# Loading an expert's gate and up weights in two halves of K tiles, each with its own wait

## The chip, the cores and the metric

The kernel runs on one core of one Trainium2 chip. The metric is the device time of one execution in microseconds (us). Five engines work side by side and meet at semaphores: TensorE (PE: matmuls and transposes), VectorE (DVE), ScalarE (ACT), GpSimd (POOL) and SyncE (SP), which here does almost nothing but issue DMAs. Sixteen DMA engines carry the transfers of all queues; a DMA counts as landed when all sixteen have added one to its semaphore.

## The reference, cut to what matters

One layer of a streaming encoder on 512 tokens of width 1024 (all float32): a mixer (Mamba-2 and windowed attention, merged), then a mixture of experts. Only the experts matter here:

```python
N_EXPERTS = 64; TOP_K = 6; EXPERT_FF = 256        # D_MODEL = 1024, SEQ = 512
out = (jax.nn.silu(n @ s_gate) * (n @ s_up)) @ s_down            # shared expert
for e in range(N_EXPERTS):
    hid = jax.nn.silu(n @ e_gate[e]) * (n @ e_up[e])             # 1024 -> 256, twice
    out = out + (hid @ e_down[e]) * combine[:, e:e + 1]          # 256 -> 1024
```

`combine` is zero but for the six experts that each token is routed to. Each expert has three float32 matrices of 1 MB (gate, up, down), so the 64 experts are 192 MB of weights, each used once.

## The kernel before

After the mixer and the routing, the kernel knows for each expert the list of its tokens. It then works through **units**. A unit is either one expert with up to 128 tokens (a single) or two experts with up to 64 tokens each (a pair); a pair puts one expert in each half of the 128 columns. There are 36 units in a fixed order (`UNITS`, four of whose experts are known at build time, 0 to 3), and then one turn of a loop of `LAST` = 6 pairs: 42 units in this run.

For a unit, POOL gathers its token rows from DRAM with an indirect DMA (L675), PE transposes them (`turn_in`, L1783), ACT and DVE scale them into `xsT`, PE multiplies them by gate and up in eight K tiles (`gate_up`, L1795), ACT and DVE make the hidden rows, PE transposes those (`hidden_T`, L1810) and multiplies by down (`down`, L1803), DVE scales the result (L1331) and POOL scatters the rows to DRAM (L688). PE runs these interleaved: gate and up of unit n, `turn_in` of n+1, `down` of n-1, `hidden_T` of n.

**The weights.** Six slots in SBUF each hold the gate and up (`gu(s)`, 2 MB) and the down (`dn(s)`, 1 MB) of one expert. SP fills them: `load_gu` (L460 to L462) issues one DMA for gate and one for up, both on the semaphore `gu_in[s]`, `load_dn` (L465) one DMA on `dn_in[s]`. Each of these DMAs moves 1 MB: 128 partitions of 8 KB, which lie together in DRAM too (a partition holds K rows 8p to 8p+7, hence `"e (p k) f -> e p k f"`). SP refills a slot's gate and up once the unit that used them has been multiplied (`gu_ready`, L489 and L505), and its down one unit later (`ey_ready`). All of SP's DMAs go through one queue, in the order of issue. PE waits for both DMAs of each of the unit's experts ahead of the first K tile:

```python
for r in UNITS[un]:
    pe.wait_ge(gu_in[SLOT[r]], 32 * NTH[r])     # L1857: gate and up of the whole expert
...
gate_up(un % 2, [SLOT[r] for r in UNITS[un]])   # L1862: K tiles 0 to 7
```

**The tail.** When all units are done, SP loads the six rows of each token back (L522, twelve DMAs of 1 MB into the slots), PE and DVE add them up, and the result is normalised and stored. These loads wait for nothing but their own semaphores, among them `early_in[0]` to `early_in[7]`, which served the first stage of the kernel (32 counts each) and stand idle between.

Of the kernel before, what the change touches and what calls it, by code (L numbers as in the profile page):

```python
# [15 lines left out]
T = SEQ // P  # L16
KC = D // P
# [32 lines left out]
RING = 4  # L50

HALF = P // 2
SLOTS = 6
# [3 lines left out]
LAST = 6  # L57
# [11 lines left out]
def plan():  # L69

    ranks = {"F": iter(range(FIXED)), "S": iter(range(FIXED, SINGLES)), "P": iter(range(SINGLES, SEQ0))}
    units = [[next(ranks[kind]) for _ in range(1 + (kind == "P"))] for kind in KINDS]
    used = [r for unit in units for r in unit] + list(range(SEQ0, NE))
    loads = list(range(FIXED)) + [r for r in used if r >= FIXED]
    slot, nth, refill = {}, {}, [[] for _ in units]
    for i, r in enumerate(loads):
        slot[r] = i if i < SLOTS else slot[used[i - SLOTS]]  # L80
        nth[r] = 1 + sum(slot[q] == slot[r] for q in loads[:i])
        if i >= SLOTS and r < SEQ0:
            refill[[used[i - SLOTS] in unit for unit in units].index(True)].append(r)
    return units, slot, nth, refill, loads[FIXED:SLOTS]


UNITS, SLOT, NTH, REFILL, FIRST = plan()


def hybrid_ssd_swa_moe_adaln_block(nc, a):  # L90
# [9 lines left out]
    blocks = [(w_in, OFF_XBC + WB * i) for i in range(XBC // WB)]  # L100
# [26 lines left out]
    OUTER = 6  # L127
    PARTS = [slice(0, 1), slice(1, 3), slice(3, KC)]
    NLATE = 4 * KC
    LATE_ORDER = (1, 2, 0, 3)  # L130
    LATE_AT = ((0, 2), (1, 0), (1, 2), (2, 0))

    w_gate = a["exp_w_gate"][0].rearrange("e (p k) f -> e p k f", k=KC)
    w_up = a["exp_w_up"][0].rearrange("e (p k) f -> e p k f", k=KC)
# [7 lines left out]
    with ExitStack() as ctx:  # L142
# [3 lines left out]
        def sem(name):  # L146
            return ctx.enter_context(nc.semaphore(name))
# [119 lines left out]
        def gu(s):  # L267
            return gu_lo[:, s - 2, :, :, :] if s in (2, 3) else gu_hi[:, s if s < 2 else s - 2, :, :, :]
# [42 lines left out]
        w_slot = [sem(f"w_slot{i}") for i in range(RING)]  # L311
        x_in = [sem(f"x_in{t}") for t in range(T)]
        vec_in, rows_in, c_in = sem("vec_in"), sem("rows_in"), sem("c_in")
        early_in = [sem(f"early_in{i}") for i in range(KC)]
# [42 lines left out]
            sem("sy_read"))  # L357
        list0_in, list0_ready = sem("list0_in"), sem("list0_ready")
        gu_in = [sem(f"gu_in{s}") for s in range(SLOTS)]
        dn_in = [sem(f"dn_in{s}") for s in range(SLOTS)]  # L360
        meta_done, upper_done = sem("meta_done"), sem("upper_done")
        gathered = [sem(f"gathered{b}") for b in range(2)]
# [26 lines left out]

        def rows_in_part(t, part):  # L390

            return (x_in[t], 48 if t == 0 else 32) if part == 2 else (early_in[2 * t + part], 48)

        def entry(half, v):
            rows = slice(HALF * half, HALF * half + HALF)
# [7 lines left out]
        def _(sp):  # L403
# [53 lines left out]
            def which(src, e):  # L457
                return src[e] if isinstance(e, int) else src[bass.ds(e, 1)].rearrange("o p k f -> (o p) k f")

            def load_gu(s, e):  # L460
                sp.dma_start(gu(s)[:, 0, :, :], which(w_gate, e)).then_inc(gu_in[s], 16)  # L461
                sp.dma_start(gu(s)[:, 1, :, :], which(w_up, e)).then_inc(gu_in[s], 16)  # L462

            def load_dn(s, e):
                sp.dma_start(dn(s)[:, :, :], which(w_down, e)).then_inc(dn_in[s], 16)  # L465
# [32 lines left out]
            with sp.Fori(0, count) as j:  # L498
                for m in range(LAST):
                    ids = [sp.value_load(table[0:1, bass.ds(j * (2 * LAST) + (2 * m + i), 1)], min_val=0,  # L500
                                         max_val=EMPTY) & (NE - 1) for i in range(2)]
                    slots = [SLOT[SEQ0 + 2 * m + i] for i in range(2)]
# [26 lines left out]
        def _(pool):  # L529
# [70 lines left out]
            pool.wait_ge(uT_ready, T)  # L600
            for n in range(NLATE):
                if n >= 4:
# [136 lines left out]
        def _(act):  # L739
# [119 lines left out]
            for i in range(D // WB):  # L859
# [6 lines left out]
                if i == 1:  # L866

                    act.wait_ge(late_used, NLATE)
                    act.dma_start(h[:, :, :], x_v).then_inc(x_in[0], 16)
# [69 lines left out]
        def _(dve):  # L939
# [170 lines left out]
            def late_step(m):  # L1110
                s, k = m // KC, m % KC
                dve.wait_ge(late_in[m % 4], 16 * (m // 4 + 1))
                if k == 0:
                    dve.tensor_scalar(late_acc[:, s, :], h[:, m % 4, :], silc[:, 0:1], None, ALU.mult).then_inc(late_used, 1)
                else:
                    dve.wait_ge(late_used, m)
                    dve.scalar_tensor_tensor(out=late_acc[:, s, :], in0=h[:, m % 4, :], scalar=silc[:, k:k + 1],
                                             in1=late_acc[:, s, :], op0=ALU.mult, op1=ALU.add).then_inc(late_used, 1)

            scores(0)  # L1120
            for c in range(NCH):
# [3 lines left out]
                for m in range(2 * c, 2 * c + 2):  # L1125
                    late_step(m)
            for m in range(2 * NCH, NLATE):
                late_step(m)
            diagonal = work[:, 4 * SEQ:4 * SEQ + D]

            def late_out(n):

                s = LATE_ORDER[n]
                dve.wait_ge(late_ready, n + 1)
# [22 lines left out]
            for i in range(D // WB):  # L1157
# [13 lines left out]
                if (i, 2) in LATE_AT:  # L1171
                    late_out(LATE_AT.index((i, 2)))
            dve.wait_ge(late_read, len(LATE_ORDER))
            dve.wait_ge(x_in[0], 32)
# [248 lines left out]
        def _(pe):  # L1423
# [227 lines left out]
            def late_sum(n):  # L1651

                pe.wait_ge(late_used, NLATE)
                if n >= 1:
                    pe.wait_ge(late_read, n)
                for half in range(2):
                    ins = pe.matmul(ps[:, 3 + 4 * half, :], ones[:, :],
                                    late_acc[:, LATE_ORDER[n], BANK * half:BANK * half + BANK], start=True, stop=True)
                ins.then_inc(late_ready, 1)
# [19 lines left out]
            pe.wait_ge(merged_done, KC)  # L1679
            pe.wait_ge(late_read, len(LATE_ORDER))  # L1680

# [98 lines left out]
            def turn_in(b, landed):  # L1780
                pe.wait_ge(gathered[b], landed)
                for k in range(KC):
                    ins = pe.transpose(ps[:, k // 4, P * (k % 4):P * (k % 4) + P],  # L1783
                                       xs[:, b, :].rearrange("p (f k) -> p k f", k=KC)[:, k, :], ident[:, :])
                ins.then_inc(exT_ready, 1)

            def parts(slots):

                return [(slice(0, P), slots[0])] if len(slots) == 1 else \
                    [(slice(HALF * i, HALF * i + HALF), s) for i, s in enumerate(slots)]  # L1790

            def gate_up(b, slots):
                for k in range(KC):
                    for rows, s in parts(slots):
                        ins = pe.matmul(ps[rows, 2 + b, :], xsT[:, b, k, rows], gu(s)[:, :, k, :],  # L1795
                                        start=(k == 0), stop=(k == KC - 1))
                ins.then_inc(gu_ready, 1)
# [9 lines left out]
            def hidden_T(ready):  # L1807
                pe.wait_ge(hid_done, ready)
                for jj in range(2):
                    ins = pe.transpose(ps[:, 4, P * jj:P * jj + P], hid[:, :].rearrange("p (f j) -> p j f", j=2)[:, jj, :],  # L1810
                                       ident[:, :])
                ins.then_inc(ht_ready, 1)
# [42 lines left out]
            for un in range(BEFORE):  # L1855
                for r in UNITS[un]:
                    pe.wait_ge(gu_in[SLOT[r]], 32 * NTH[r])  # L1857
                pe.wait_ge(exT_act, un + 1)
                pe.wait_ge(exT_dve, un + 1)
                if un >= 2:  # L1860
                    pe.wait_ge(hid_done, un - 1)
                gate_up(un % 2, [SLOT[r] for r in UNITS[un]])  # L1862
                turn_in((un + 1) % 2, 16 * ((un + 1) // 2 + 1))
                if un >= 1:
                    pe.wait_ge(hT_done, un)
                    if un >= 2:
                        pe.wait_ge(ey_dve, un - 1)
                    else:
                        pe.wait_ge(sy_read, T)
                    for r in UNITS[un - 1]:  # L1870
                        pe.wait_ge(dn_in[SLOT[r]], 16 * NTH[r])
                    down([SLOT[r] for r in UNITS[un - 1]])
                hidden_T(un + 1)
            pairs = [[SEQ0 + 2 * m + i for i in range(2)] for m in range(LAST)]
            previous = [UNITS[BEFORE - 1]] + pairs[:LAST - 1]
            count = load_turns(pe)
            with pe.Fori(0, count) as j:
                for m in range(LAST):
                    at = j * LAST + (BEFORE + m)
                    for r in pairs[m]:  # L1880
                        pe.wait_ge(gu_in[SLOT[r]], j * (32 * 2 * LAST // SLOTS) + 32 * NTH[r])
                    pe.wait_ge(exT_act, at + 1)
                    pe.wait_ge(exT_dve, at + 1)
                    pe.wait_ge(hid_done, at - 1)
                    gate_up(m % 2, [SLOT[r] for r in pairs[m]])
                    turn_in((m + 1) % 2, j * (16 * LAST // 2) + 16 * ((BEFORE + m + 1) // 2 + 1))
                    pe.wait_ge(hT_done, at)
                    pe.wait_ge(ey_dve, at - 1)
                    for r in previous[m]:
                        pe.wait_ge(dn_in[SLOT[r]], j * (16 * 2 * LAST // SLOTS) + 16 * NTH[r])  # L1890
                    down([SLOT[r] for r in previous[m]])
                    hidden_T(at + 1)
# [43 lines left out]
```

## Time and profile before

| | us |
|---|---|
| median of three runs | 1293.59 (1291.52 to 1294.53) |
| the profiled execution | 1292.14 |
| its span, first to last instruction | 1290.4 |

| engine | busy, share of the span |
|---|---|
| PE matmuls | 1187.4 us, 92% |
| DVE | 480.3 us, 37% |
| ACT | 246.4 us, 19% |
| POOL | 196.2 us, 15% |

All times below are of the profiled execution, in us from its first instruction. The first unit begins at 689, the last gate and up end at 1229, and the tail runs from 1244 to 1290. A DMA "packet" is one contiguous piece, here one partition's share of a DMA. A DMA share is the packets' time over the time of 16 engines; two packets of one engine can overlap a little in the records, so that it can come out above 1.

### The profile page before, as it was taken

The page shows a single profiled execution, that of the slowest core. Times are in us where ns is not written, and L with a number is a line of the kernel's source. Part 1 is how long each engine was busy: PE and PEld are TensorE (multiplying, and loading weights), DVE is VectorE, ACT ScalarE, POOL GpSimd, SP SyncE. Part 2 cuts the span into 40 slices and gives each one's busy share as a digit, 9 for nine tenths or more (in the row PEclk, how much of TensorE's full clock was granted, in tenths as well). Part 3 has the DMA queues.
Part 4 walks back from the last instruction along what each step waited for, and adds up shares of the span by engine and source line. Part 5 has one row for each costly group of instructions (what it writes and reads, how often), then busy time and mean ns, then how long its engine had stood idle before and what let it go on. Part 6 is the DMA issues. An engine that isn't in the chain of part 4 may idle for free. (4 is left out here: it accounts for less than half of the span.)

```text
span 1290.4 us, 13395 instructions
## 1 busy us (share of the span) xinstructions
PE 1187.4 (92%) x4803; PEld 611.3 (47%) x4803; DVE 480.3 (37%) x994; ACT 246.4 (19%) x611; POOL 196.2 (15%) x320
## 2 busy tenths in 40 slices
PE   4999999998999999999999999999989999967866
PEld 2535864555554444458854444444434444423322
DVE  4686035655566211104764222233222322212225
ACT  2141122233441000001121111112111211111101
POOL 5000021111002000010351212221212121211100
PEclk9999999999999999999999999999999999988988
DMA  9742242213449232337256999999999999999647
GB/s 300 192 131 65 66 137 93 90 42 131 131 131 307 84 130 66 96 104 315 93 204 265 346 421 421 423 423 421 413 409 410 395 400 403 377 388 421 268 189 289
DMA packets 108105, 322.28 MB, mean 250 GB/s; under 512 B 14500, under 2 KB 67832, under 8 KB 81032
## 3 DMA queue, kind: packets, MB, share of 16 engines
q1 hardware_dynamic: 87824, 269.37, 54.6%
q0 software_dynamic: 18688, 47.30, 10.4%
q10 hardware_dynamic: 1528, 4.77, 1.0%
q8 instruction: 38, 0.62, 0.2%
q14 instruction: 27, 0.22, 0.0%
HBM read 314.49 MB, written 26.82 MB: 264 GB/s over the span
## 5 line engine op out<-in xcount | busy, mean ns | idle before, releaser
L1795 PE MATMUL ps<-gu_hi,xsT 128*64 128x512 f32 (+1 forms) x704 | 241.8, 614 | 30.1 <-DMA gu_hi<-in_exp_w_up_dram 11.6
L1795 PE MATMUL ps<-gu_lo,xsT 128*64 128x512 f32 (+1 forms) x320 | 145.8, 609 | 9.8 <-issue 6.0
L1795 PEld LDWEIGHTS ps<-gu_hi,xsT 128*64 128x64 f32 (+1 forms) x704 | 84.6, 155 | 140.2 <-issue 138.6
L1335 DVE SCALAR_TENSOR_TENSOR hid<-ps,wgt,gated 128x256 f32<-128x256 f32 x42 | 20.3, 484 | 306.9 <-ACT gated L913 306.9
L1803 PE MATMUL ps<-dn_hi,hidT 128*64 128x512 f32 (+1 forms) x352 | 119.9, 597 | 1.3 <-DVE hn L1331 1.1
L1442 PE MATMUL ps<-n1T,ring 128*128 128x512 f32 x256 | 111.9, 593 | 0.0
L1672 PE MATMUL ps<-n1T,ring 128*128 128x512 f32 x256 | 110.9, 592 | 0.7 <-ACT attT L857 0.7
L688 POOL DMA_INDIRECT expert_rows<-hn,meta x42 | 41.9, 998 | 412.8 <-DVE hn L1331 371.0
L1331 DVE TENSOR_TENSOR hn<-ps,g_row 128x1024 f32<-128x1024 f32 x42 | 51.4, 1225 | 95.2 <-PE ps L1803 95.2
L913 ACT ACTIVATE gated<-ps 128x256 f32<-128x256 f32 x42 | 16.1, 384 | 333.2 <-PE ps L1795 333.2
L1795 PEld LDWEIGHTS ps<-gu_lo,xsT 128*64 128x64 f32 (+1 forms) x320 | 51.1, 165 | 60.3 <-issue 59.8
L1672 PEld LDWEIGHTS ps<-n1T,ring 128*128 128x128 f32 x256 | 48.6, 190 | 61.6 <-issue 60.7
L1442 PEld LDWEIGHTS ps<-n1T,ring 128*128 128x128 f32 x256 | 48.1, 190 | 58.7 <-issue 58.7
L1803 PE MATMUL ps<-dn_lo,hidT 128*64 128x512 f32 (+1 forms) x160 | 72.5, 595 | 0.2 <-DMA dn_hi<-in_exp_w_down_dram 0.2
L1450 PE MATMUL ps<-ring,n1T 128*128 128x256 f32 x320 | 70.9, 382 | 0.0
L903 ACT ACTIVATE xsT<-ps,mod 128x128 f32<-128x128 f32 x172 | 64.8, 457 | 28.4 <-PE ps L1783 28.4
L1450 PEld LDWEIGHTS ps<-ring,n1T 128*128 128x128 f32 x320 | 61.0, 192 | 9.3 <-issue 1.2
L1803 PEld LDWEIGHTS ps<-dn_hi,hidT 128*64 128x64 f32 (+1 forms) x352 | 38.9, 150 | 48.1 <-issue 46.3
L1325 DVE TENSOR_SCALAR xsT<-ps,mod 128x128 f32<-128x128 f32 x172 | 58.8, 404 | 7.1 <-PE ps L1783 7.1
L1635 PE MATMUL ps<-xbcT,ring 128*128 128x512 f32 x128 | 58.4, 599 | 0.0
L1687 PE MATMUL ps<-ring,raw 128*128 128x256 f32 x256 | 56.6, 380 | 1.7 <-DVE work L1167 1.7
L1783 PEld LDWEIGHTS ps<-ident,hn 128*128 128x128 f32 x344 | 42.9, 191 | 31.1 <-issue 27.5
(331 smaller groups left out, 1341.6 us busy)
## 6 DMA issues: line engine op xcount, KB each, us to landing
gu_hi<-in_exp_w_gate_dram SPq DMA_DIRECT2D x44, 1024.0 KB
gu_hi<-in_exp_w_up_dram SPq DMA_DIRECT2D x44, 1024.0 KB
dn_hi<-in_exp_w_down_dram SPq DMA_DIRECT2D x44, 1024.0 KB, 29.2
ring<-in_w_in_dram SPq DMA_DIRECT2D x21, 1024.0 KB, 5.5
gu_lo<-in_exp_w_gate_dram SPq DMA_DIRECT2D x20, 1024.0 KB
gu_lo<-in_exp_w_up_dram SPq DMA_DIRECT2D x20, 1024.0 KB
dn_lo<-in_exp_w_down_dram SPq DMA_DIRECT2D x20, 1024.0 KB
h<-in_ada_w_dram POOLq DMA_DIRECT2D x32, 512.0 KB, 4.8
```

Of the source, the lines that this page charges most:

```text
L688: pool.indirect_dma_start(out=rows_d[:, :], out_offset=bass.IndirectOffsetOnAxis(ap=meta[:, c, 1:2], axis=0), in_=ys[:, b, :], in_offset=N ...
L903: ins = act.activation(xsT[:, b, k, :], ps[:, 0, P * k:P * k + P], ACT.Identity, bias=B2[:, k:k + 1], scale=A2[:, k:k + 1])
L1325: ins = dve.tensor_scalar(xsT[:, b, k, :], ps[:, 1, P * (k - 4):P * (k - 4) + P], A2[:, k:k + 1], B2[:, k:k + 1], ALU.mult, ALU.add)
L1331: dve.tensor_tensor(ys[:, b, :], flat(ps[:, 5:7, :]), g2_row[:, :], ALU.mult).then_inc(ey_dve, 1)
L1442: ins = pe.matmul(bank, w[:, k, lo:lo + P], n1T[:, k, :], start=(k == 0), stop=(k == KC - 1))
L1450: ins = pe.matmul(bank[:, 0:WB], n1T[:, k, P * t:P * t + P], w[:, k, :], start=(k == 0), stop=(k == KC - 1))
L1635: ins = pe.matmul(ps[:, 1, :], w[:, k, P * (m % 2):P * (m % 2) + P], uT[:, k, :], start=(k == 0), stop=(k == KC - 1))
L1672: ins = pe.matmul(ps[:, 4 * jj + b, :], w[:, k, P * jj:P * jj + P], src[:, k, :], start=(k == 0), stop=(k == KC - 1))
L1687: ins = pe.matmul(ps[:, 2 * (t % 2) + b // 2, WB * (b % 2):WB * (b % 2) + WB], mergedT[:, k, P * t:P * t + P], w[:, k, :], start=(k == 0), ...
L1783: ins = pe.transpose(ps[:, k // 4, P * (k % 4):P * (k % 4) + P], xs[:, b, :].rearrange("p (f k) -> p k f", k=KC)[:, k, :], ident[:, :])
L1795: ins = pe.matmul(ps[rows, 2 + b, :], xsT[:, b, k, rows], gu(s)[:, :, k, :], start=(k == 0), stop=(k == KC - 1))
L1803: ins = pe.matmul(ps[rows, 5 + half, :], hidT[:, jj, rows], dn(s)[:, jj, BANK * half:BANK * half + BANK], start=(jj == 0), stop=(jj == 1))
```

## The change

`load_gu` issues four DMAs instead of two: gate and up of K tiles 0 to 3 on `gu_in[s]`, then gate and up of K tiles 4 to 7 on a second semaphore of the slot. PE waits for the first pair ahead of K tile 0 as before (the counts stay 32 per expert) and for the second ahead of K tile 4. The second semaphore is `early_in[s]`, which already stands at 32, so the tail's loads move to other semaphores.

```diff
+    HALVES = (slice(0, KC // 2), slice(KC // 2, KC))
@@
+        rows_of = early_in[SLOTS:] + [sem(f"rows_of{t}") for t in range(KC - SLOTS, T)]
@@
         def rows_in_part(t, part):
-            return (x_in[t], 48 if t == 0 else 32) if part == 2 else (early_in[2 * t + part], 48)
+            if part == 0:
+                return rows_of[t], 48 if t < KC - SLOTS else 16
+            if part == 1:
+                last = len(blocks) - 1 - (len(blocks) - 1 - t) % RING
+                return w_slot[t], 16 * (last // RING + (1 if t == RING - 1 else OUTER // 2)) + 16
+            return x_in[t], 48 if t == 0 else 32
+
+        def rest_in(s, loads):
+            return early_in[s], loads + 32
@@
             def load_gu(s, e):
-                sp.dma_start(gu(s)[:, 0, :, :], which(w_gate, e)).then_inc(gu_in[s], 16)
-                sp.dma_start(gu(s)[:, 1, :, :], which(w_up, e)).then_inc(gu_in[s], 16)
+                for ks, landed in zip(HALVES, (gu_in[s], early_in[s])):
+                    sp.dma_start(gu(s)[:, 0, ks, :], which(w_gate, e)[:, ks, :]).then_inc(landed, 16)
+                    sp.dma_start(gu(s)[:, 1, ks, :], which(w_up, e)[:, ks, :]).then_inc(landed, 16)
@@
-            def gate_up(b, slots):
+            def gate_up(b, slots, loads):
                 for k in range(KC):
+                    if k == KC // 2:
+                        for s, seen in zip(slots, loads):
+                            pe.wait_ge(*rest_in(s, seen))
                     for rows, s in parts(slots):
@@
-                gate_up(un % 2, [SLOT[r] for r in UNITS[un]])
+                gate_up(un % 2, [SLOT[r] for r in UNITS[un]], [32 * NTH[r] for r in UNITS[un]])
@@
-                    gate_up(m % 2, [SLOT[r] for r in pairs[m]])
+                    gate_up(m % 2, [SLOT[r] for r in pairs[m]],
+                            [j * (32 * 2 * LAST // SLOTS) + 32 * NTH[r] for r in pairs[m]])
```

## Rows read from the trace of the kernel before

**Rows 1.** The page: DMA busy tenths, GB/s, in 40 slices.

```profile
DMA  9742242213449232337256999999999999999647
GB/s 300 192 131 65 66 137 93 90 42 131 131 131 307 84 130 66 96 104 315 93 204 265 346 421 421 423 423 421 413 409 410 395 400 403 377 388 421 268 189 289
```

**Rows 2.** Windows: stretch, length, engines busy, clock, DMA share, GB/s.

```profile
core 0: us, PE busy (x) PEld busy (x) DVE busy (x) ACT busy (x) POOL busy (x), PEclk, DMA share, GB/s
750.00:800.00 50.00, 50.00 (x202) 21.37 (x199) 13.34 (x34) 9.10 (x24) 10.90 (x20) 1.00 1.02 421
...
1000.00:1050.00 50.00, 48.16 (x169) 22.53 (x166) 13.16 (x32) 9.10 (x24) 9.46 (x16) 1.00 1.00 399
...
706.00:1226.00 520.00, 478.21 (x1842) 210.16 (x1844) 131.61 (x320) 90.93 (x240) 96.02 (x162) 0.98 0.98 395
...
1206.00:1226.00 20.00, 16.79 (x74) 6.51 (x72) 3.30 (x8) 2.27 (x6) 3.65 (x7) 0.91 0.43 176
```

**Rows 3.** Waits of PE, 706 to 1245: total us, times, longest.

```profile
PE ps L1795 <- issue: 15.8, 7, 2.9
PE ps L1795 <- DMA gu_hi<-in_exp_w_up_dram: 15.2, 5, 8.6
PE ps L1795 <- DMA gu_lo<-in_exp_w_up_dram: 7.7, 3, 4.3
```

**Rows 4.** Timeline of PE, 1132 to 1243: start, us, what, [idle before it].

```profile
1140.67 9.40 PE L1795 MATMUL ps<-gu_hi,xsT 128*64 128x512 f32 x32 [8.63 <-DMA gu_hi<-in_exp_w_up_dram]
...
1173.11 1.08 PE L1795 MATMUL ps<-gu_hi,xsT 128*64 128x512 f32 x1 [4.31 <-DMA gu_lo<-in_exp_w_up_dram]
...
1205.33 0.61 PE L1795 MATMUL ps<-gu_lo,xsT 128*64 128x512 f32 x1 [2.20 <-DMA gu_hi<-in_exp_w_up_dram]
...
1220.74 1.08 PE L1795 MATMUL ps<-gu_hi,xsT 128*64 128x512 f32 x1 [3.21 <-DMA gu_lo<-in_exp_w_up_dram]
```

**Rows 5.** Chain that ended last, 1131 to 1250: start, us, what.

```profile
1192.40 28.00 DMA gu_lo<-in_exp_w_up_dram
...
1220.74 8.62 PE ps L1795 x32
...
1243.93 5.00 DMA gu_hi<-expert_rows
```

**Rows 6.** The view of line 465, the loads of down.

```profile
DMA to landing us min/median/max: 20.1/29.2/34.1
```

**Rows 7.** DMA view, 706 to 1226: queue, packets, MB, share; then issues.

```profile
q1 hardware_dynamic: 24768, 180.37, 85.2%
q0 software_dynamic: 11744, 24.67, 12.7%
...
gu_hi<-in_exp_w_gate_dram SPq DMA_DIRECT2D x39, 1024.0 KB
...
gu_lo<-in_exp_w_gate_dram SPq DMA_DIRECT2D x18, 1024.0 KB
```

**Rows 8.** DMA view, 1249 to 1274 (the tail's loads, packets of 8 KB).

```profile
q1 hardware_dynamic: 1464, 10.68, 101.5%
```

**Rows 9.** DMA view, 56 to 60 (a load in packets of 4 KB).

```profile
q1 hardware_dynamic: 190, 0.65, 39.7%
```

**Rows 10.** DMA view, 238 to 243 (a load in packets of 1 KB).

```profile
q1 hardware_dynamic: 514, 0.51, 29.1%
```

**Rows 11.** Timeline of SP, 891 to 905: start, us that the issue took, what.

```profile
894.33 0.33 SPq L461 DMA_DIRECT2D gu_lo<-in_exp_w_gate_dram  x1
894.75 8.16 SPq L462 DMA_DIRECT2D gu_lo<-in_exp_w_up_dram  x1
```

**Rows 12.** Timeline of PE, 680 to 760: the second unit.

```profile
698.83 7.09 PE L1795 MATMUL ps<-gu_hi,xsT 128*64 128x512 f32 x32 [1.19 <-ACT xsT L903]
```

**Rows 13.** Timeline, 1243 to 1290: DVE takes the third and the twelfth load.

```profile
1253.88 1.23 DVE L1412 TENSOR_TENSOR dn_hi<-dn_hi 128x1024 f32<-128x1024 f32 x1 [13.36 <-DMA dn_hi<-expert_rows]
...
1276.37 1.23 DVE L1412 TENSOR_TENSOR dn_lo<-dn_lo 128x1024 f32<-128x1024 f32 x1 [1.02 <-DMA dn_lo<-expert_rows]
```

## The prediction

> **What bounds the kernel now.** I read the page's slices first. From slice 23 on (706 us) the DMA row stands at 9 and the rate at 421 to 423 GB/s, later at 377 to 410 [rows 1]. The windows say it with more digits: the DMA share is 1.02 at 421 GB/s between 750 and 800, 1.00 at 399 between 1000 and 1050, and 0.98 over the whole stretch from 706 to 1226 [rows 2]. PE is busy too (478 of 520 us), so both are candidates. Which wait ends last decides. PE's waits ahead of gate and up come to 15.8 + 15.2 + 7.7 = 38.7 us in 15 stalls [rows 3]. Eight of them are put down to an up weight; the seven "issue" ones stand ahead of gate_up of a pair, where nothing but its own loads is awaited, and I count them as loads as well. They come late, when the stock of loaded experts is used up: 8.63, 4.31, 2.20 and 3.21 us are among the last [rows 4]. The chain ends the same way: an up load is issued at 1192.40, lands 28.00 us later at 1220.40, the last gate_up starts at 1220.74 and takes 8.62 us, and the tail follows [rows 5]. Every down load whose landing is known took 20.1 to 34.1 us from issue to landing [rows 6], against 5.00 us for a load into an idle queue [rows 5]. So the queue never runs dry between 706 and the last issue, and its slowest engine works without a break until then.
>
> One more thing must be seen. The last 20 us before the final landing have a DMA share of only 0.43 [rows 2]: most engines are done and one or a few still work. A load has landed only when its last engine has, so the slowest engine sets the time, and idle time on the others is no reserve. Gathers and scatters go row by row over the same engines, and lists that fill a slot only in part can load them unevenly; that would be a lasting unevenness.
>
> **The bytes do not change, the packets do.** The DMA view of this stretch has 24768 packets with 180.37 MB on SP's queue [rows 7]. At 8192 B that is some 22016 data packets, 128 for each of 172 DMAs, and 16 small ones per DMA for the semaphore: 57 gates (39 + 18 [rows 7]), 57 ups and 58 downs. After the change each gate or up is two DMAs of 128 packets of 4 KB. Per engine: 57 x 2 x 8 = 912 packets of 8 KB become 1824 of 4 KB, and 114 semaphore packets are added.
>
> Prices. 8 KB: a share of 101.5% of 16 engines in 25 us is 406 us; the 1464 packets are 1304 of data and 160 small, so about 310 ns each [rows 8]. 4 KB: 39.7% of 4 us x 16 is 25.4 us for 158 of data and 32 small, so 159 ns [rows 9]. 1 KB: 29.1% of 5 us x 16 is 23.3 us for 498 and 16 small, so 46.5 ns [rows 10]. The line through the last two has 37.5 ns per KB and 9 ns at zero, which is what a small packet costs, and 9 + 8 x 37.5 = 309 fits the first. A packet thus costs 9 ns beside its bytes. Two of 4 KB are 318 against 310:
> - middle: 912 x 8 ns = 7.3 us and 114 x 9 ns = 1.0 us, so 8.3 us on each engine.
> - low: the share of 101.5% shows that neighbours overlap, 0.015 x 400 us over 1464 packets = 4 ns each. Then (912 + 114) x 5 ns = 5.1 us.
> - high: in the crowded stretch a packet of 8 KB costs 321 ns (85.2% of 8320 us, less 25 us of small ones, over 22016) and one of 4 KB on POOL's queue 167 ns (12.7%, less 51, over about 6020) [rows 7]. 912 x (334 - 321) = 11.9, with the small ones 12.9 us.
> I take 7.5, nearer to the clean rows, as the slowest engine has the least company at the end.
>
> **The head start.** At the last pair the order becomes: four halves of the first expert, then low gate, low up, high gate, high up of the second. PE can begin when the low halves of both have landed, that is two DMAs of 512 KB before the end: 2 x (8 x 159 + 9) = 2.56 us. The first half of gate_up takes 8.62 / 2 = 4.3 us there (3.5 at full clock, from 7.09 [rows 12]), longer than 2.56, so the second wait is met when PE reaches it. Gain 2.5 us; with a gather between the halves it could be 2.9, and 2.2 if the stopped PE takes up again as late as it does now (1220.40 to 1220.74). Behind the added wait stand K tiles 4 to 7, then turn_in of the next unit, down of the last one and hidden_T; ACT's gate (L913) and DVE wait for them. All of that is 2.5 us earlier, once.
> In each earlier stall the same head start only moves the stall: PE is ready 2.5 us sooner for the next load, which lands when the engine has delivered it. Slots come free 2.5 us sooner too, so SP can issue sooner, into a queue that holds 20 us of work [rows 6]; that delivers nothing sooner.
>
> **What costs nothing.** The added waits of PE (one or two per unit): where they are met, PE's rows touch, as across the waits that stand between its steps now; without that cover it is the 0.34 us of restart, for the few units that stop. SP's issues: two more per expert at 0.33 us each [rows 11] with some 0.1 around, 1.7 us per pair, and the downs behind them are issued that much later, hidden by the 20 us of queue; uncovered it would be 1.7 us once at the end. The gates and ups of the first seven experts are issued before 706 and are not in the count; the second unit waits for ACT's xsT and not for a load [rows 12], so they have time to spare. The tail's loads change only the semaphore that they count on: nothing, and if the counts were wrong it would show as a different order of PE's and DVE's rows there.
>
> **The sum.** 1292.1 + 7.5 - 2.5 = 1297.1 against the profiled execution, +5.0 us. The median of the runs is 1293.6, 1.5 above that execution, so I forecast 1298.6, rounded to 1298.5. By the bounds: 5.1 - 2.9 = +2.2 (1295.8) and 12.9 - 2.2 = +10.7 (1304.3).
>
> **A rule that speaks against the change.** Twelve loads of 1 MB are queued at the tail; the third is used from 1253.88 and the twelfth from 1276.37 [rows 13], 2.50 us per load, which is what 8 packets of 310 ns take. The fixed part of a load (5.00 - 2.5 = 2.5 us [rows 5]) is paid once and not per load. The Trainium skill, "DMA: Bandwidth & Descriptors", section "Bandwidth", asks to batch DMAs to 1 MiB or more, and its section "Anatomy of one DMA" fits 2.0 us plus bytes over 436 GB/s to each DMA of GpSimd's path. Estimated by that page, gate and up of an expert would go from 2 x 4.4 to 4 x 3.2 us, some 4 us more per expert; that no load here pays it while others are queued is what the rows say. It is rival E.
>
> **The rivals.**
> A, the forecast: 60%.
> B, faster, PE is the bound after all. If the engines had room for the packets and the stalls were only lateness of each single load, every stall would shrink by up to 2.5 us for good. The 15 stalls of 38.7 us lose all but what exceeds 2.5 (6.1 + 1.8 + 0.7 of the longest), about 30 us: 1264. For it: PE is busy 478 of 520 us [rows 2] and SP waits for slots that PE frees. Against: a DMA share of 0.98, and 20 us of queue behind every load. 12%.
> C, no change: the low price of the packets and a head start that counts at the end in full, or a slowest engine that is less hindered because the others have less queued ahead. +2.6 or less, down to -2.6: 1291 to 1296. 13%.
> D, slower than forecast, the queue holds fewer bytes. SP's issue takes 0.33 us when there is room and 8.16 us when there is none [rows 11]. If room is counted in packets or in DMAs, a queue of the same number of places holds 3 MB in five DMAs where it held 3 MB in three: 60% of the bytes. Fast engines can then run less far ahead of the slowest. If the slowest is always the same one it costs nothing; if they take turns, the rate falls. It fell from 421 to 399 GB/s as the stock shrank [rows 2]; a third of such a step, 1.8% of the 326 us after 900, is 6 us on top of the forecast: 1303 to 1312. 12%.
> E, the fixed cost per DMA is paid: 114 x 2.5 us = 285 us, 1580. 1%.
> F, the change does not do what it says: the half tile is not seen as one piece, and the packets become 1 KB. 912 x (8 x 46.5 - 310) = 57 us: 1350. 2%.
>
> **How the numbers follow.** A measurement of this kernel can tell about 0.2%, 2.6 us, from no change. Of A, most lies above +2.6 (a price of 5.1 to 5.3 us is its only part below): 0.53 slower, 0.07 same. With B 0.12 faster; C 0.13 same; D, E and F 0.15 slower: faster 0.12, same 0.20, slower 0.68. The range leaves out B, E and F and the upper end of D, some 0.2 together, and reaches through most of C: 1293 to 1306. A's own range is 1295.8 to 1304.3, or about 1297 to 1306 against the median.
>
> **What would show it.** Right: gate and up appear as 512 KB DMAs, the packets of SP's queue rise by about 16400 in the same stretch at the same MB, the DMA share stays near 0.98 and the last up lands some 7.5 us later, after which gate_up ends some 5 us later than 1229.4. The stalls of PE ahead of K tile 0 get shorter, none stands ahead of K tile 4, and their sum stays near 39 + 5 us. D would show as more SP time in issues, and a lower rate with no more packets to explain it. The prediction is wrong if the last landing does not move: then the engines had room, and B is the case.

## The result, and the profile after

| | us |
|---|---|
| before, median of seven runs | 1293.63 (1291.52 to 1294.55) |
| changed, median of seven runs | 1298.06 (1296.61 to 1300.49) |
| ratio | 1.0038, 95% interval 1.0026 to 1.0050 |
| the profiled executions | 1292.14 and 1296.61, spans 1290.4 and 1294.9 |

The changed kernel is 0.38% slower, 4.9 us with an interval of 3.4 to 6.5; the forecast was 5.0 us, 1298.5.

The page of the changed kernel, granted clock, DMA and GB/s in 40 slices, and SP's queue over the whole span:

```profile
PEclk9999999999999999999999999999999989988978
DMA  9742242213449232237257999999999999999846
GB/s 300 191 130 65 66 143 86 85 46 131 130 133 312 76 130 65 97 112 303 89 203 270 352 416 417 419 412 405 406 391 397 387 385 381 399 394 407 346 195 285
...
q1 hardware_dynamic: 106256, 269.38, 55.5%
```

The first three saturated slices stand at 416 to 419 GB/s where they stood at 421 to 423 [rows 1], and one slice near the end (the 38th) has filled up, 346 for 268: the stream lasts longer. The windows and the DMA view of the same stretch as before, changed kernel:

```profile
750.00:800.00 50.00, 50.00 (x200) 21.45 (x198) 13.16 (x32) 9.08 (x24) 10.64 (x19) 1.00 1.02 418
...
1000.00:1050.00 50.00, 47.33 (x174) 21.44 (x171) 13.16 (x32) 9.08 (x24) 10.41 (x18) 1.00 0.98 382
...
706.00:1226.00 520.00, 481.11 (x1830) 209.46 (x1826) 131.60 (x320) 90.76 (x240) 93.63 (x158) 0.96 1.00 394
```

```profile
DMA packets 52693, 205.10 MB, mean 394 GB/s; under 512 B 10073, under 2 KB 10073, under 8 KB 45279
## 3 DMA queue, kind: packets, MB, share of 16 engines
q1 hardware_dynamic: 41134, 180.00, 87.5%
...
gu_hi<-in_exp_w_gate_dram SPq DMA_DIRECT2D x78, 512.0 KB, 11.7
```

SP's queue has 41134 - 24768 = 16366 packets more [rows 7] for the same 180 MB, and its share went from 85.2% to 87.5%: 2.3% of 520 us is 12 us more of the mean engine's time on record, and the whole share from 0.98 to 1.00 [rows 2]. The end of the stream did not move by that much (below). The last 20 us before the last landing of a weight, here that of a down load at 1234, show why the two can differ:

```profile
1214.00:1234.00 20.00, 18.19 (x87) 7.43 (x84) 3.35 (x9) 2.65 (x7) 2.36 (x4) 0.98 0.59 234
```

The share is 0.59 where it was 0.43 in the last 20 us of the kernel before, 1206 to 1226 [rows 2]: the faster engines finish nearer to the slowest, and it is the slowest that sets the end.

The chain that ended last, at its end, and the loads of down, changed kernel:

```profile
1208.18 17.89 DMA gu_lo<-in_exp_w_up_dram
1226.07 0.34 issue
1226.41 7.09 PE ps L1811 x32
1233.50 1.09 PE ps L1796 x8
```

```profile
DMA to landing us min/median/max: 4.8/20.5/25.4
```

The last low up lands at 1226.07 and the last gate_up begins at 1226.41, 5.7 us later than in the kernel before [rows 5]. The high up behind it lands at 1228.53 by the last of the sixteen counts on its semaphore in the trace: 8.1 us later than the last up of before, and 2.46 us after the low one, which is the head start of this pair. Gate_up ends at 1233.50, 4.1 us later than 1229.36, because this time it ran at full clock (7.09 us against 8.62). That belongs to the execution and not to the change, as a second profile of the same kernel shows below; over the whole stretch the granted clock is lower, a mean of 0.96 against 0.98 [rows 2].

PE's waits from 706 on, changed kernel:

```profile
PE ps L1811 <- DMA gu_hi<-in_exp_w_up_dram: 16.1, 6, 7.7
PE ps L1819 <- DMA dn_hi<-in_exp_w_down_dram: 11.9, 4, 4.6
...
PE ps L1811 <- DMA gu_lo<-in_exp_w_up_dram: 5.9, 2, 4.1
PE ps L1811 <- issue: 3.6, 3, 2.9
PE ps L1819 <- DMA dn_lo<-in_exp_w_down_dram: 1.8, 2, 1.0
```

Ahead of gate and up PE waits 25.6 us instead of 38.7 [rows 3]. But it now waits 13.7 us for down weights (L1819 is the old L1803), for which it waited 0.2 us in one stall before. Together 39.3 us.

### The profile page after: what moved, and what is told of

Same layout as the page of the kernel before. It is cut to its first block, busy times and chain, and to the rows that moved or that the text cites. A ratio compares the mean times of both kernels' runs of the same rounds, so it can differ in the third digit from the quotient of the medians.

```text
span 1294.9 us, 13726 instructions
## 1 busy us (share of the span) xinstructions
PE 1193.0 (92%) x4803; PEld 612.5 (47%) x4803; DVE 480.4 (37%) x994; ACT 246.1 (19%) x611; POOL 196.2 (15%) x320
## 4 chain that ended last, share of the span: by engine, by line
PE 59%; SPq 25%; DMA 6%; DVE 5%; issue 3%; ACT 1%; POOL 0%; POOLq 0%; DVEq 0%
PE ps L1685 13%; SPq L475 10%; PE ps L1455 7%; SPq L474 7%; PE ps L1811 7%; SPq L478 5%; PE ps L1463 4%; PE ps L1700 4%; PE ps L1819 4%; PE ps L1648 2%; PE ps L1494 2%; PE ps L1755 2%; PE ps L1926 2%; DMA dn_hi<-in_exp_w_down_dram 2%; DMA dn_lo<-in_exp_w_down_dram 2%
## 5 line engine op out<-in xcount | busy, mean ns | idle before, releaser
L1819 PE MATMUL ps<-dn_hi,hidT 128*64 128x512 f32 (+1 forms) x352 | 125.4, 623 | 9.4 <-DMA dn_hi<-in_exp_w_down_dram 7.3
L1819 PE MATMUL ps<-dn_lo,hidT 128*64 128x512 f32 (+1 forms) x160 | 75.1, 614 | 5.4 <-DMA dn_hi<-in_exp_w_down_dram 4.6
L1819 PEld LDWEIGHTS ps<-dn_hi,hidT 128*64 128x64 f32 (+1 forms) x352 | 40.1, 156 | 58.4 <-issue 56.8
## 6 DMA issues: line engine op xcount, KB each, us to landing
gu_hi<-in_exp_w_gate_dram SPq DMA_DIRECT2D x88, 512.0 KB, 13.7
dn_hi<-in_exp_w_down_dram SPq DMA_DIRECT2D x44, 1024.0 KB, 20.5
```

The source lines that it names most:

```text
L1819: ins = pe.matmul(ps[rows, 5 + half, :], hidT[:, jj, rows], dn(s)[:, jj, BANK * half:BANK * half + BANK], start=(jj == 0), stop=(jj == 1))
```

## The experiments

Theory P is the one of the forecast: the DMA stream sets the end, each added packet costs 5 to 9 ns of the slowest engine, and the head start is worth 2.5 us, once, at the end. The texts on record name the rivals: H (the head start is worth much more), N (it is worth nothing), M (the price is one per DMA and not per packet) and B (PE sets the pace).

| kernel | ratio to before | 95% interval | us |
|---|---|---|---|
| changed (first, again) | 1.0038, 1.0045 | 1.0026 to 1.0050, 1.0031 to 1.0059 | +4.9, +5.8 |
| changed, waits for all (first, again) | 1.0072, 1.0059 | 1.0058 to 1.0086, 1.0045 to 1.0072 | +9.3, +7.6 |
| 4 KB packets, two DMAs | 1.0044 | 1.0029 to 1.0060 | +5.7 |
| 2 KB packets, two DMAs | 1.0137 | 1.0123 to 1.0152 | +17.7 |
| cut by halves of the partitions | 1.3375 | 1.3327 to 1.3423 | +436 |
| cut by even and odd partitions | 1.0009 | 0.9997 to 1.0021 | +1.2 |
| PE 10 us late | 1.0013 | 1.0004 to 1.0022 | +1.7 |
| halves for the last pair | 0.9982 | 0.9971 to 0.9993 | -2.3 |
| lows first for the last pair | 0.9965 | 0.9951 to 0.9979 | -4.5 |
| lows first for the last two pairs | 0.9970 | 0.9959 to 0.9981 | -3.9 |

(The last column is the ratio less one times 1293.)

**The loads of the change without its head start.** All four halves are awaited ahead of K tile 0.

```diff
-                    if k == KC // 2:
+                    if k == 0:
                         for s, seen in zip(slots, loads):
                             pe.wait_ge(*rest_in(s, seen))
```

> The changed kernel with its wait for the second halves moved ahead of K tile 0: the four half loads stay, PE's head start is gone. Theory P (the price is that of the added packets, the head start is worth 2.5 us once, at the end): the kernel before +7.0 us, 1300.6, ratio 1.0054, so 2.5 us above the changed kernel. Rival H (the head start helps at every stall, and the loads cost more than was seen): clearly above that, 1305 or more. Rival N (the head start is worth nothing): the same as the changed kernel, 1298.1, ratio 1.0035.

+9.3 us; the profile of this run has the last gate_up at 1228.46, 7.7 us later than in the kernel before. Its waits of PE:

```profile
PE ps L1811 <- DMA gu_hi<-in_exp_w_up_dram: 27.0, 11, 8.6
PE ps L1811 <- DMA gu_lo<-in_exp_w_up_dram: 10.9, 5, 4.0
PE ps L1819 <- DVE hn L1344: 1.1, 1, 1.1
PE ps L1819 <- DMA dn_hi<-in_exp_w_down_dram: 0.4, 1, 0.4
```

Here 37.9 us of the load waits (27.0 + 10.9) stand ahead of gate_up and only 0.4 ahead of down. So the 13.7 us at down in the changed kernel come from the head start: PE arrives sooner at down and finds the down loads, which are queued behind the high halves, still on their way. The size of the head start lay above the forecast (4.4 us between the two first measurements, which were made beside different runs of the kernel before), so both kernels ran once more beside each other, with no edit.

> The changed kernel once more, beside the others on this chip: theory P: ratio 1.0038 as before.

> The changed kernel with its second wait moved ahead of K tile 0, once more, on the same chip as the changed kernel itself. The first time it stood 0.34% above the changed kernel, 4.4 us, between runs of different calls. Theory P: the head start is worth 2.5 us, ratio 1.0057 beside 1.0038. Rival H (it is worth more, since it is used at several stalls): 4.4 us, ratio 1.0072.

This time 1.0059 against 1.0045, 1.8 us. The two estimates, 4.4 and 1.8, each uncertain by some 2.4 us, enclose 2.5; together they are 3.1, uncertain by 1.7. That speaks against rival N. It does not exclude H's 4.4 by itself; the runs with halves for the last pair alone (below) and the 2.46 us between low and high up say more.

The second profile of the changed kernel is of a slower execution (1301.04 us, the slowest of its six). The end of its chain and its waits:

```profile
1212.09 17.86 DMA gu_lo<-in_exp_w_up_dram
1230.29 8.78 PE ps L1811 x32
```

```profile
PE ps L1811 <- DMA gu_hi<-in_exp_w_up_dram: 19.0, 6, 8.0
PE ps L1819 <- DMA dn_hi<-in_exp_w_down_dram: 11.7, 5, 5.0
PE ps L1811 <- issue: 7.9, 5, 2.9
PE ps L1811 <- DMA gu_lo<-in_exp_w_up_dram: 4.3, 2, 2.4
PE ps L1819 <- DMA dn_lo<-in_exp_w_down_dram: 1.5, 2, 1.1
```

Again 13.2 us stand at down. But the stalls sum to 44.4 us here and not 39.3, the last low up lands at 1229.95 and not 1226.07, and the last gate_up takes 8.78 us and not 7.09. One profile of one execution is therefore good for where the time goes, and not for its size to a few us.

**Packets or DMAs.** The slot is laid out with gate and up side by side for each part of K, so that a whole gate is still one DMA, but in two or four pieces per partition. This is the kernel before with that edit (the multiplication, not shown, reads the same `gw`).

```diff
+        SPLIT = 2                       # 4 in the run with 2 KB
+        def gw(s):
+            return gu(s).rearrange("p a k f -> p (a k f)").rearrange("p (h a k f) -> p h a k f", h=SPLIT, a=2, k=KC // SPLIT)
@@
-                sp.dma_start(gu(s)[:, 0, :, :], which(w_gate, e)).then_inc(gu_in[s], 16)
+                sp.dma_start(gw(s)[:, :, 0, :, :], which(w_gate, e).rearrange("p (h k) f -> p h k f", h=SPLIT)).then_inc(gu_in[s], 16)
```

> The kernel before, with gate and up interleaved in the slot by halves of K tiles: still one DMA of 1 MB for gate and one for up, but in 256 packets of 4 KB instead of 128 of 8 KB; PE waits for both as before. Theory P (price per packet): 912 more packets per engine, no more DMAs: +4.6 to +7.3 us, about 1299.5, ratio 1.0046. Rival M (price per DMA: its issue, its semaphore, its place in the queue): no change, 1293.6, ratio 1.000. Places of the queue: if counted in packets, a down load takes some 20 us from issue to landing as in the changed kernel; if counted in DMAs, 29 us as in the kernel before.

> The same with packets of 2 KB: 3 x 912 more packets per engine than the kernel before. Theory P (a fixed price per packet of 5 to 9 ns): three times the step of the 4 KB run, +14 to +25 us, about 1312, ratio 1.014. Rival M (price per DMA): 1293.6. If the smaller room of the queue were what costs, the step would grow faster than the packets: 30 us or more.

+5.7 us for 912 packets more per engine, 6.2 ns each (4.1 to 8.5 by the interval); +17.7 us for 2736 more, 6.5 ns each (5.8 to 7.2 by the interval). Both lie in the forecast's 5 to 9, and the step looks linear: 3.1 times for three times the packets. Rival M (price per DMA) is refuted as the whole account, as no DMA was added.

The room in SP's queue can be read from these runs too, from the time of a down load from issue to landing. With 4 KB packets in two DMAs:

```profile
DMA to landing us min/median/max: 4.7/22.9/25.5
```

and with 2 KB packets:

```profile
DMA to landing us min/median/max: 4.9/17.3/22.1
```

The median is 29.2 in the kernel before [rows 6], 22.9 and 17.3 here with the same number of DMAs. At nearly the same rate a shorter time in the queue means fewer bytes in it. Packets are not all of it, though: counted by packets alone (384, 640 and 1152 for the three matrices of one expert) the estimate from 29.2 would be 17.5 and 9.7. The time grew no faster than the packets did, so this smaller room costs nothing that can be seen.

**More DMAs, the same packets.** Four DMAs of 512 KB per expert, cut by partitions; PE waits for all four.

```diff
-                for ks, landed in zip(HALVES, (gu_in[s], early_in[s])):
-                    sp.dma_start(gu(s)[:, 0, ks, :], which(w_gate, e)[:, ks, :]).then_inc(landed, 16)
+                for ps_, landed in zip((slice(0, HALF), slice(HALF, P)), (gu_in[s], early_in[s])):
+                    sp.dma_start(gu(s)[ps_, 0, :, :], which(w_gate, e)[ps_, :, :]).then_inc(landed, 16)
```

> Four DMAs of 512 KB per expert as in the changed kernel, but cut by partitions: 64 partitions of 8 KB each, so the packets stay at 8 KB and 128 per MB; PE waits for all four ahead of K tile 0. Theory P: only the small semaphore packets are added, 114 per engine at 5 to 9 ns: +0.6 to +1.0 us, 1294.5, ratio 1.0007. Rival M (price per DMA or its place in the queue): as slow as the changed kernel without its head start, 1300.6, ratio 1.0054. A down load's time from issue to landing: near 29 us if places are packets, near 20 us if they are DMAs.

Neither theory had this: 1730 us. The windows of this run from 800 to 1600, and its DMA view from 1000 to 1400:

```profile
800.00:1600.00 800.00, 459.74 (x1468) 195.14 (x1466) 106.75 (x259) 73.17 (x193) 78.21 (x132) 0.78 1.02 218
```

```profile
q1 hardware_dynamic: 11526, 78.14, 90.4%
```

The engines are busy all the time (1.02), but move 218 GB/s, everything together, instead of 395 before [rows 2]. 90.4% of 6400 us over some 9540 packets of 8 KB is about 605 ns each on average, whole downs included, where a packet of 8 KB took 321 before. Packets did not multiply; they slowed down. The run therefore says nothing on the price of a DMA, and the same cut was made so that each DMA reaches all over SBUF (the edit against the run before):

```diff
-                for ps_, landed in zip((slice(0, HALF), slice(HALF, P)), (gu_in[s], early_in[s])):
+                for ps_, landed in zip((slice(0, P, 2), slice(1, P, 2)), (gu_in[s], early_in[s])):
```

> As the run with the loads cut by partitions, but one DMA takes the even partitions and the other the odd ones, so that each DMA reaches all of SBUF's partitions. Packets stay at 8 KB; 114 DMAs more; PE waits for all four. If it was the half of the partitions that made that run slow (its packets took some 575 ns instead of 320), this one is fast again. What then remains over the kernel before is the price of the added DMAs alone: theory P, small packets only: +0.6 to +1.0 us, 1293.6 to 1294.4. From the difference of the two runs with packets of 4 KB (four DMAs 1.0072, two DMAs 1.0044) the price would be 3 to 4 us: ratio 1.0028. Rival M (the whole loss is per DMA): ratio 1.007.

```profile
q1 hardware_dynamic: 26608, 180.41, 85.3%
```

```profile
DMA to landing us min/median/max: 4.9/27.4/31.5
```

+1.2 us (-0.4 to +2.7, so not clear of nothing), with 1840 small packets more in the stretch from 706 to 1226 and the share where it was (85.3% against 85.2% [rows 7]). 114 more DMAs cost about 1 us and take little room in the queue (27.4 us for 29.2). And it was the half of the partitions that slowed the run before, as nothing else differs between the two. With this, the price of the change's loads adds up within the noise: 5.7 for the packets and 1.2 for the DMAs, 6.9 (uncertain by some 2.5), against 9.3 and 7.6 measured with both (by some 1.8 each).

**Who sets the pace.** 12 useless multiplications ahead of gate_up of unit 8, in the kernel before.

```diff
+                if un == 8:
+                    for _ in range(12):
+                        pe.matmul(ps[:, 7, :], xsT[:, 0, 0, :], gu(SLOT[UNITS[un][0]])[:, :, 0, :], start=True, stop=True)
                 gate_up(un % 2, [SLOT[r] for r in UNITS[un]])
```

> The kernel before, with 12 added multiplications of 128x512 into an unused bank ahead of gate_up of unit 8 (10.3 us of PE, their result is used by nothing), at about 790 us, where the queue of loads is full and PE is not waiting for loads. If the DMA stream sets the end (theory P): the 10 us are taken from later stalls, +0 to +1 us, 1294.0, ratio 1.0003, and PE's stalls ahead of gate_up come to some 28 us instead of 38.7. Rival B (PE sets the pace of this stretch): +10 us, 1303.9, ratio 1.008.

```profile
PE ps L1795 <- DMA gu_hi<-in_exp_w_up_dram: 14.6, 4, 8.6
PE ps L1795 <- DMA gu_lo<-in_exp_w_up_dram: 7.8, 3, 4.3
PE ps L1795 <- issue: 6.8, 4, 2.9
```

+1.7 us for 10.3 us of PE. The stalls ahead of gate_up fell to 29.2 us, from 38.7: 9.5 us of the delay were taken from them. Rival B, PE as the bound, would have had +10. The 1.7 us are more than the 0 to 1 of the expectation; in this profile the last gate_up began at 1222.58, 1.8 us later, but here already the second unit began 1.7 us later than in the profile of the kernel before (700.55 for 698.83), long ahead of the added work. The last up lands at 1222.24 for 1220.40, so against that start the end of the loads moved by 0.1 us. So in this execution the added work cost nothing, and where the 1.7 us of the ratio come from stays open.

**The head start where it counts.** All experts whole but those of the last pair of the loop, and only there a second wait. In the first kernel each expert's halves follow one another; in the second the low halves of both experts go first, and this is its edit, cut:

```diff
+                    for half in ((0,), (1,)) if m == LAST - 1 else (None,):   # (0,) lows, (1,) highs, None whole
+                        for i in range(2):
+                            load_gu(slots[i], ids[i], half)
@@
-                    if k == KC // 2:
+                    if k == KC // 2 and loads is not None:
```

> The kernel before, with the halves and the second wait for the last pair of the loop alone; all other experts load gate and up whole. Theory P: the packet price falls from 57 experts to 2 (0.3 us), the head start at the end stays in full: -2.2 us, 1291.4, ratio 0.9983. Rival H (the head start works at every stall): hardly more than no change at this one place would be a sixth of it or less, -0.5 us. Rival N (the head start is worth nothing): 1293.6 to 1294.

> As the run before, and the low halves of both experts of the last pair are issued ahead of both high halves. PE can begin 2 MB (5 us) before the last landing, and it is free 3.2 us before it in the kernel before. Theory P: the first half of gate_up (3.5 us) is done by about 1221 and the second starts at the landing of the highs, 1220.7, so gate_up ends near 1224.5 instead of 1229.4, where part of the gain is that the clock need not fall: -3.2 to -4.9 us, about 1289.8, ratio 0.997. Rival N: 1293.6.

-2.3 and -4.5 us, as theory P had it (-2.2; -3.2 to -4.9). Both intervals exclude no change. The profile of the first is of one of its slower executions (1292.91 us) and shows no gain: the pair before the last took 10.02 us at the lower clock, and PE came too late to wait for the last pair. So its -2.3 us rest on the medians. The chain of the second one:

```profile
1178.39 28.65 DMA gu_hi<-in_exp_w_up_dram
1207.04 0.34 issue
1207.38 7.09 PE ps L1816 x32
...
1219.57 7.02 PE ps L1816 x32
1226.59 1.08 PE ps L1801 x8
```

The last load wait on the chain is now one unit earlier: after 1207.38 gate_up, turn_in, down and hidden_T follow each other without a wait for a load. Gate_up ends at 1226.59, 2.8 us sooner than 1229.36: 1.2 us of it are the earlier start (1219.57 for 1220.74) and 1.6 us the full clock (7.02 us for 8.62). What remains in front is the stall of that unit, so the same was done for two pairs (`m >= LAST - 2` in both places).

> Lows first for the last two pairs of the loop instead of the last one; all other loads whole. Theory P: in the run with the last pair alone PE came from the stall of 2.21 us ahead of the pair before (at 1207.38), after which it ran without a stop: last gate_up 1219.57 to 1226.59. With a head start there too it begins the last gate_up at about 1217.4 and ends it at 1224.5, just after the last landing: 2.1 us less than that run, ratio about 0.995, 1287. Rival N (the rest is set by something else): as that run, 0.9965.

```profile
1196.63 19.55 DMA gu_lo<-in_exp_w_up_dram
1216.19 0.37 issue
1216.56 8.92 PE ps L1816 x32
1225.48 1.09 PE ps L1801 x8
```

```profile
1205.16 0.61 PE L1816 MATMUL ps<-gu_lo,xsT 128*64 128x512 f32 x1 [0.76 <-DMA gu_hi<-in_exp_w_up_dram]
...
1216.56 0.61 PE L1816 MATMUL ps<-gu_hi,xsT 128*64 128x512 f32 x1 [2.64 <-DMA gu_lo<-in_exp_w_up_dram]
```

0.9970, no better than one pair (0.9965). Here a wait ahead of K tile 4 is seen for once: the pair before the last had begun, stood still for 0.76 us and went on at 1205.16. PE is then ahead and waits 2.64 us for the lows of the last pair; it starts at 1216.56, 3.0 us sooner than in the other kernel, but takes 8.92 us instead of 7.02. Those windows, 1207 to 1233, first for one pair, then for two:

```profile
1207.00:1233.00 26.00, 24.49 (x118) 9.74 (x120) 6.60 (x16) 4.54 (x12) 4.69 (x8) 1.00 0.49 183
```

```profile
1207.00:1233.00 26.00, 22.14 (x100) 8.63 (x98) 6.60 (x16) 4.54 (x12) 3.09 (x5) 0.93 0.46 175
```

The granted clock is 1.00 in the unbroken run (2.4 GHz) and 0.93 with the stall (a part at 1.2 GHz). Gate_up ends 1.1 us sooner in this profile, 1225.48, but the medians show no gain: the 2.1 us of the expectation weren't there. It had the start of the last gate_up nearly right (1217.4) and had not counted on the clock.

## Why the prediction was right

**What bounds the kernel.** Right: the stream of loads. Ten microseconds of extra PE work cost 1.7, and added packets cost time on a kernel in which nothing else was changed. The last gate_up moved with the last landing.

**The price of the packets.** 7.5 us was taken, between 5.1 and 12.9. Measured: 9.3 and 7.6 with the loads as in the change, and 5.7 + 1.2 for packets and DMAs apart; 8.5 on average by the first way and 6.9 by the second, on either side of the term. In the first profile the last up lands 8.1 us later, 7.0 when the later start of the second unit (1.2 us) is taken off. Per packet 6.2 to 6.5 ns, between the 5 (with the overlap of the records) and 9 (without) that the rows of before gave. The records alone would have said more: 12 us of the mean engine's time, near the high end of 12.9. I took 7.5 because the slowest engine has the least company at the end; no run tests that reason, and that the total came within 0.1 us of the forecast (4.9 for 5.0; 5.8 the second time) is in part luck.

**The head start.** 2.5 us, once, was right in size: 4.4 and 1.8 by the direct comparisons, 2.3 (with the 0.3 of its own packets 2.6) where it was the only thing changed, and 2.46 between the landings of low and high up. Right also that every earlier stall is only moved. What I had left open is where to. It went to the down loads, which follow the gate and up loads in the queue: 13.7 us of PE's waits now stand there. I had written that the stalls would sum to 39 + 5; they sum to 39.3 in the first profile and to 44.4 in the second. In the first the 4.5 us of the span are found in PE's busy time instead, 1193.0 for 1187.4 us, at a mean granted clock of 0.973 for 0.981: what PE loses to the clock is taken from its stalls, as with the late PE. The second unit of that execution already began 1.2 us later (700.01 for 698.83). In the second profile of the same kernel it began at 698.82, so that difference is one of executions. The forecast of the sum could not be met by one profile to a few us, and should have said so.

**What was to cost nothing** did, as far as the profiles show: no wait stands ahead of K tile 4 in the changed kernel, and the tail from the last scatter on is as before within 0.3 us.

**The range.** The sum of the forecast was already moved to the median (1298.6), and so were A's bounds, 1295.8 to 1304.3. The "about 1297 to 1306 against the median" adds the 1.5 us a second time, and the upper end of the range, 1306, rests on that. The measured 1298.06 lies inside either way.

**The rivals.** B (PE is the bound, 1264) fell with the late PE. C (no change) is out by the interval. D was half right: the queue does hold fewer bytes (20.5 us from issue to landing for 29.2), and the fast engines run less far ahead (a share of 0.59 for 0.43 in the last 20 us). SP's issue of an up took 1048 ns in the median, for half the bytes, where it took 2072. But no price for it shows. E (a fixed cost per DMA) is refuted by +1.2 us for 114 DMAs, 10 ns each (24 at most) and not 2.5 us. F didn't happen: packets of 4 KB.

## What to carry to other kernels

When transfers are the bound, ask first what a change does to the packets: here the same bytes in half or a quarter of the packet size cost 6.2 to 6.5 ns per added packet and engine, all along the stream, while a head start on the data is paid out only where the stream ends. So cut the last load and leave the others whole: that kernel, with the low halves of both experts first, is 0.35% faster than before (0.21 to 0.49) where the full change is 0.4% slower. A stall that an earlier start removes reappears at the next load in the queue, here down.

## What the runs showed of the hardware that I had not expected

- Loads of gate and up into partitions 0 to 63 or 64 to 127 alone, two thirds of the bytes, brought the whole stream to 218 GB/s at a DMA share of 1.02, with about 605 ns per packet of 8 KB. With even and odd partitions the rate is back. The Trainium skill, "SBUF — State Buffer", section "Door 1: The DMA port swizzle", says that a range of 64 partitions reaches only 8 of SBUF's 16 ports. It gives some 218 GB/s for them, and by its mapping even partitions reach all 16. The direction of both runs agrees. The equal figure is in part chance: by the page's 218 for the halves and the measured 421 for whole downs, the mix would reach an estimated 260. Why it was slower still stays open.
- The room in SP's queue goes by packets more than by DMAs or bytes, though not in proportion: a down load takes 29.2 us from issue to landing in packets of 8 KB, 27.4 with 114 more DMAs of the same packets, 22.9 with gate and up in 4 KB and 17.3 in 2 KB.
- The last gate_up took 7.09 us after a stall of 1.81 us and 8.78 after one of 1.97, in two executions of the same changed kernel, and 8.92 after 2.64 with the last two pairs in halves. But after 2.21 us a gate_up of the lows-first kernel took 7.09. The length of the stall alone does not decide whether the clock falls, and the 1.7 us at stake are most of what a head start of 2.5 us can give.
